# When the weights of the last stage are loaded: quarters in the last attention pass, pieces between products

**Profiler page.** How to read it: one execution, slowest core, us unless ns; L and a number is a source line. 1 busy time by engine, 2 the same in 40 slices (tenths; PEclk the granted TensorE clock), 3 DMA queues, 4 the chain that set the end, 5 groups by cost and what they waited for, 6 DMA issues and landing times.

```text
span 2707.4 us, 62941 instructions; the slowest of 8 cores (2682.4 to 2707.4 us)
## 1 busy us (share of the span) xinstructions
PE 2433.4 (90%) x23408; PEld 1632.5 (60%) x23408; DVE 916.6 (34%) x2319; ACT 1694.9 (63%) x1892; POOL 87.1 (3%) x178
## 2 busy tenths in 40 slices
PE   6998998977888888988988888888879979999998
PEld 3554554434555555555555555555468868888887
DVE  4766663145533332303212030300014552232222
ACT  4454451135789999999898989899924423333222
POOL 0000000110000000000000000000000000000000
PEclk9999999988999999999999999999989989999999
DMA  8899987945432332303100000000173342011000
GB/s 222 232 242 235 237 244 171 206 78 79 73 60 51 52 52 42 53 15 48 31 9 16 10 16 10 7 5 6 71 249 106 110 161 105 32 44 52 32 17 32
DMA packets 218627, 237.95 MB, mean 88 GB/s; under 512 B 110544, under 2 KB 193616, under 8 KB 209216
## 3 DMA queue, kind: packets, MB, share of 16 engines
q1 hardware_dynamic: 189200, 169.91, 22.2%
q0 software_dynamic: 29056, 63.85, 12.5%
q10 hardware_dynamic: 80, 0.16, 0.0%
HBM read 223.22 MB, written 73.20 MB: 109 GB/s over the span
## 4 chain that ended last, share of the span: by engine, by line
PE 50%; ACT 29%; DMA 6%; issue 6%; DVE 5%; SPq 4%; ACTq 1%; DVEq 0%; POOL 0%; POOLq 0%
ACT PT L955 28%; PE psS L1002 6%; PE pG L1386 6%; PE pZ L1409 4%; PE pU L1409 4%; PE pG L1300 4%; PE psS L1004 3%; DMA xq<-xb 3%; PE pU L1386 3%; PE psO L1020 3%; PE p_v L595 2%; PE pZ L1325 2%; SPq L403 2%; PE pU L1312 2%; PE psM L1040 1%
## 5 line engine op out<-in xcount | busy, mean ns | idle before, releaser
L955 ACT ACTIVATE PT<-psS 128x1024 bf16<-128x1024 f32 x1216 | 1164.7, 1012 | 126.3 <-PE psS L1004 97.5
L1002 PE MATMUL psS<-QA,KT 127*128 127x512 bf16 (+1 forms) x2176 | 668.2, 378 | 108.4 <-ACT PT L955 72.9
L1020 PEld LDWEIGHTS psO<-VAf,PT 128*128 128x128 bf16 x8704 | 410.4, 97 | 273.7 <-issue 23.8
L1020 PE MATMUL psO<-VAf,PT 128*128 128x65 bf16 x8704 | 443.8, 194 | 10.1 <-DVE OT L1134 7.0
L1134 DVE COPY OT<-psO 128x260 f32<-128x260 f32 x128 | 54.8, 428 | 813.9 <-PE psO L1020 803.5
L1002 PEld LDWEIGHTS psS<-QA,KT 127*128 127x128 bf16 (+1 forms) x2176 | 148.9, 96 | 212.2 <-issue 191.0
L494 DVE SCALAR_TENSOR_TENSOR uTw<-xq,gn,rs 128x512 bf16<-128x512 f32 x256 | 172.5, 746 | 134.7 <-ACT rs L459 127.8
L450 ACT ACTIVATE WQ<-xq 128x2048 bf16<-128x2048 f32 x64 | 121.2, 1911 | 116.4 <-DMA xq<-xb 115.0
L1575 DVE TENSOR_TENSOR GH<-yT 128x512 bf16<-128x512 bf16 x128 | 54.4, 425 | 316.5 <-ACT yT L1491 316.5
L1386 PE MATMUL pG<-u,W1m 128*128 128x256 bf16 x1376 | 158.5, 273 | 0.0
L1004 PE MATMUL psS<-uTw,ident 128*128 128x512 bf16 x384 | 149.5, 389 | 0.0
(11 more groups left out here) (216 smaller groups left out, 2808.1 us busy)
## 6 DMA issues: line engine op xcount, KB each, us to landing
xq<-xb SPq DMA_DIRECT2D x64, 1024.0 KB, 10.5
w_d<-w_m POOLq DMA_DIRECT2D x64, 256.0 KB, 4.9
xoE<-xT_own SPq DMA_DIRECT2D x8, 1024.0 KB, 5.7
W1m<-w_d POOLq DMA_DIRECT2D x2, 4096.0 KB, 25.0
ht_d<-xoE SPq DMA_DIRECT2D x8, 1024.0 KB, 5.4
KT<-w_d POOLq DMA_DIRECT2D x2, 4096.0 KB, 13.1
QA<-qn_d SPq DMA_DIRECT2D x88, 64.0 KB, 2.5
xoE<-ht_d SPq DMA_DIRECT2D x5, 1024.0 KB, 5.9
```

Of the source, the lines that this page charges most:

```text
L955: ACT.activation(probs(ps, pi), psS[q % 2][:, 0:ps.width(pi), :].rearrange("p a c -> p (a c)"), AF.Exp).then_inc(exp_done, 1)
L1002: mm = PE.matmul(psS[q % 2][:, h2, :], lhsT, rhs, start=True, stop=not biased)
L1020: mm = PE.matmul(psO[ps.idx % 2][:, 65 * h:65 * h + 65], pr[:, h2 * 512 + 128 * h:h2 * 512 + 128 * h + 128], v, start=(i == 0 and h == 0), ...
```

**Old kernel.**

| what | value |
|---|---|
| time, median of 3 runs | 2707.11 us (2707.09 to 2827.58) |
| profiled execution, its time | 2709.25 us |
| its span on core 5, the slowest | 2707.4 us |
| spans of the other cores | 2682.4 to 2703.8 us |
| TensorE busy | 2433.4 us (90%) |
| ScalarE busy | 1694.9 us (63%) |
| VectorE busy | 916.6 us (34%) |
| chain that ended last | TensorE 50%, ScalarE 29%, DMA 6%, issue 6% |
| start of the last stage | 1967 us from the start of the span |

**Reference program.**

```python
u = rms_norm(h, norm_mix_pre[l])
...
y = jax.nn.sigmoid(gate_a) * (o_a @ w_up_nsa[l]) + jax.nn.sigmoid(gate_b) * (o_b @ w_up_swa[l])
h = h + rms_norm(y @ w_out[l], norm_mix_post[l])
u = rms_norm(h, norm_mlp_pre[l])
f = jnp.square(jax.nn.relu(u @ w_mlp_in[l])) @ w_mlp_out[l]
h = h + rms_norm(f, norm_mlp_post[l])
```

**Patch.** The up and output weights are loaded by SP in four quarters of 1 MB during the last selected pass, each as soon as the scores that read that quarter of the keys are done, where POOL loaded them in one transfer at the start of `stage_ef`. The end of attention now waits for them. The first MLP weight is loaded in 8 pieces of 1 MB, each released by the count of finished up products, where two transfers of 4 MB followed directly on the up and output weights. At the start of `stage_ef` the load of the second token block stands ahead of that of the first attention output. The semaphore `wuo_in` is now declared for both stages.

```diff
@@ attention, sp
+                def wuo_load(c):
+                    SP.dma_start(out=KTf[:, S + 4096 * c:S + 4096 * c + 4096].rearrange("p (r n) -> p r n", r=4),
+                                 in_=wuo_d.ap()[:, 4 * c:4 * c + 4]).then_inc(wuo_in, 16)
+
...
                 for ps in plan.passes:
                     if ps.kind == "sel" and ps.g == 0 and ps.j + 2 < NOWN:
                         misc_load(ps.j + 2)
+                    if ps is plan.by["sel", NOWN - 1, 1]:
+                        SP.wait_ge(wuo_cast, 16 * 16)
+                        for c in range(4):
+                            SP.wait_ge(s_done, ps.p0 + 16 * c + 16)
+                            wuo_load(c)
...
                 SP.wait_ge(wg_in, 16)
+                SP.wait_ge(wuo_in, 64)
                 SP.wait_ge(uE0_in, 16)
@@ stage_ef, sp
+                u_load(1)
                 o_load(0)
-                u_load(1)
                 x_load(0)
@@ stage_ef, pool
-                POOL.wait_ge(wuo_cast, 16 * 16)
-                POOL.dma_start(out=KTf[:, S:2 * S].rearrange("p (r n) -> p r n", r=16), in_=wuo_d.ap()).then_inc(wuo_in, 16)
-                POOL.wait_ge(wuo_in, 16)
                 POOL.wait_ge(w1_cast, 32 * 16)
-                for q in range(2):
-                    POOL.dma_start(out=W1m[:, 4 * q:4 * q + 4, :], in_=w1_d.ap()[:, 4 * q:4 * q + 4, :]).then_inc(w1m_in, 16)
+                for kc in range(8):
+                    POOL.wait_ge(up_mm, 6 * kc + 2)
+                    POOL.dma_start(out=W1m[:, kc, :], in_=w1_d.ap()[:, kc, :]).then_inc(w1m_in, 16)
@@ stage_ef, pe
-                PE.wait_ge(wuo_in, 16)
+                PE.wait_ge(wuo_in, 64)
...
-                PE.wait_ge(w1m_in, 32)
+                PE.wait_ge(w1m_in, 128)
```

More of the change, by code:

```diff
@@ L250, in build @@
         wg_cast, wuo_cast, w1_cast, w2_cast = sem("wg_cast"), sem("wuo_cast"), sem("w1_cast"), sem("w2_cast")
-        wg_in, tab_cast, uE0_in = sem("wg_in"), sem("tab_cast"), sem("uE0_in")
+        wg_in, wuo_in, tab_cast, uE0_in = sem("wg_in"), sem("wuo_in"), sem("tab_cast"), sem("uE0_in")
         stage_end = sem("stage_end")
@@ L1201, in stage_ef @@
             outv = out.ap().rearrange("(c p) t -> p c t", p=128)
-            w1m_in, wuo_in = sem("w1m_in"), sem("wuo_in")
+            w1m_in = sem("w1m_in")
             w2m_in = [sem("w2m_lo_in"), sem("w2m_hi_in")]
```

**After the run.** About level: a run takes 0.45% less time than it did.

| | before | after |
|---|---|---|
| time, median of 6 runs | 2707.1 us | 2696.5 us |
| ratio | | 0.9955, 95% interval 0.9939 to 0.9971 |
| profiled execution, its span | 2707.4 us (core 5) | 2692.3 us (core 2) |
| first gate product to first MLP product, mean of 8 cores | 269.3 us | 256.4 us |
| first MLP product to the end, every core | 472.5 to 472.6 us | 472.5 us |

What follows compares the result with a forecast made beforehand. TensorE, waiting for transfers at the start of the last stage, was taken as the bound. Removing two waits and their slow products, 6.0 + 2.7 + 4.5 + 1.3 = 14.5 us, was to give 2692.6 us, range 2687 to 2700.

Steps and rivals of the forecast that it cites:

- The bound: Start of the last stage: TensorE is the bound engine and waits for transfers that queue behind weights.
- The two waits and the slow products behind them: Early last stage: second-block wait 6.0 us, its slow products 2.7; third-block wait 4.5, its slow products 1.3; sum 14.5 us.
- What frees the second block: Start of last stage: with quarters loaded earlier and the second block first in its queue, its 6.0 us wait goes.
- What frees the third block: Later in the last stage: the third block no longer shares DMA engines with the MLP weight; its 4.5 us wait goes.
- No cost at the end of attention: End of attention: the last quarter of the up and output weights lands before the stage ends, at no cost.
- Nothing is handed back downstream: Rest of the last stage: it is TensorE work, so the whole 14.5 us gain is kept.
- counter-case: Last stage: weight pieces meeting attention-output loads, plus slower loads elsewhere, cost some 2 us in each of seven blocks; time 2707 us.
- The size: Whole kernel: a gain of 14.5 us, to 2692.6 us, range 2687 to 2700; within 2% has chance 0.98.

**Why the prediction was right, and where it was not.**

The kernel became 0.45% faster, 12.2 us by the ratio, because the third token block of the last stage (512 KB) no longer lands together with the first MLP weight. In the kernel before it was caught by the two 4 MB transfers of that weight and landed some 31 us after its issue, 9 us late on average: the weight was issued before the block's queue was empty, on four cores 0.7 to 1.2 us ahead of the block, on the other four 1.8 to 3.2 us behind it but while the residual block in front of it was still under way. Once the weight flowed, the DMA engines moved one packet of 0.5 KB from the block's queue for each packet of the weight, 29 KB on average (212 and 212 in 21 us on one core). In the changed kernel the first piece of the weight is issued 11 us behind the block, and the block lands after 4 to 5 us. In a kernel that differs from the changed one only in the weight, loaded whole in two transfers, moving the whole weight from 0.5 us behind the block's load to 1.25 us ahead of it, all else equal, moved the block's landing from 7.4-9.5 us (four cores read) to 24.5-26.6 us after its issue, and the gate stretch (from a core's first gate product to its first MLP product, mean over cores, 269.3 us in the kernel before) from 253.2 us (the same four cores) to 263.9 us (264.2 us on those four).

- **The bound.** TensorE stands for transfers at the head of the last stage, and nothing else there is in its way: right. Every us by which the gate products came earlier reached the end; the MLP behind it took 472.5 us in every kernel.
- **The two waits and the slow products behind them, 6.0 + 2.7 + 4.5 + 1.3 = 14.5 us.** As a total this held: both waits went, and on the mean of all cores they had been worth 14.9 us. As a sum of four terms it was wrong. The wait for the second block is not a gain of its own: with the order alone changed in the kernel before, it vanished, the wait for the third block grew from 8.7 to 13.9 us, and the time stayed the same (ratio 1.0005). The third block's landing was set by the transfers and not by TensorE, so time won ahead of it is waited away. Its wait had to go for any of the 14.5 us to count.
- **What frees the second block.** The prediction gave the credit to two parts together: the up and output weights loaded in quarters before the stage, and the second block's load put ahead of the attention output. Either is enough: with the quarters taken back no core waited for it (gate stretch 257.8 us), with the order put back none did either (257.1 us), against 256.4 us with both.
- **What frees the third block.** The prediction said that it had to share the DMA engines with the MLP weight, and that it would come free once it met no weight. It did come free, but sharing alone was not the fault: with the quarters and the new order, the weight loaded whole, 0.5 us behind the block, left it unharmed, and the gate stretch was 253.2 us (the changed kernel has 256.6 us on the same four cores; the ratios to the kernel before, 0.9917 with an interval of 0.9894 to 0.9939 and 0.9955 with 0.9939 to 0.9971, point the same way and touch). Nor was the backlog alone the fault: with the up and output weights back in one transfer at the start of the stage and the MLP weight in pieces, the block landed after 5.2 to 10.3 us. It takes a large weight that begins to flow while much of the block's queue still waits; on the core whose rows the prediction read, the block had been issued 2.6 us ahead of the weight, but behind the residual block, and took 31.4 us. The step that failed is reading the cause from the overlap, and not from what stood in front of the block when the weight came.
- **No cost at the end of attention, which now waits for the quarters.** Right: 8.97 us from the last value product to the first gate product, 8.94 us before.
- **Nothing is handed back downstream.** This step missed, and the prediction's own counter-case (pieces of the MLP weight that meet the load of an attention output) named the place: the sixth piece is released by the same up product as the attention output of the fifth block. It cost 0.4 + 2.0 us of waits and 0.3 us of slow products on average, 6.2 us on the slowest core (1.46 + 3.26 + 1.49). With the pieces released at other up products these waits were gone and the stretch was 253.7 us. The counter-case put 2 us on each of seven blocks; it was one block of eight, and the second piece, released together with the attention output of the second block, stopped one core for 0.22 us.
- **The size.** 2692.6 us was forecast and 2696.5 us measured. Of the 14.5 us forecast, 12.9 us were found in the gate stretch and 12.2 us by the ratio; the late waits and their slow products, 2.7 us, which the sum put at nothing, are more than that miss, since the two early waits were worth 0.4 us more than forecast and 0.7 us of the gain was not traced. What is left of the distance to 2696.5 us is within the scatter with which the cores reach the last stage, 20 us wide within one execution.

Open: the pieces alone in the kernel before were not tried, nor the quarters alone, so it is not shown what either brings without the other parts. Nor is it shown why the stretch with the weight issued ahead of the block grew by 10.7 us when its waits and slow products account for 8.9 us (7.3 us of waits and 1.6 us of slow products).

**What to carry to other kernels.**

When two waits of one engine are both ended by transfers from the same backlog, do not add them: removing the first only lengthens the second, until the transfer that lands last is moved. Issue the small load that is needed soon ahead of the large one that is needed late, and with nothing in front of it in its own queue (here half a microsecond was enough); cutting the large one into pieces was then not needed, and pieces tied to a steady count can meet the loads of the block loop, as the sixth did here. Judge a change of this size by the stretch that it touches on all cores, since the time of the slowest core carries the scatter of everything ahead.

**What the runs showed of the hardware.**

- A load of 512 KB in small rows, issued 1.25 us behind 8 MB in large rows from another queue, landed after 24.5 to 26.6 us on all eight cores; issued 0.5 us ahead of them, after 7.4 to 9.5 us on the four that were read; alone, after 4 to 5 us. Issued ahead of the large pair but behind 1 MB in its own queue, it took 29.6 to 32.7 us.
- While two queues had work, the engines moved packets from them one for one, 29 KB on average in one and 0.5 KB in the other: 174 packets (5.18 MB) from one and 174 (0.09 MB) from the other in the same 12 us, and 212 (6.42 MB) and 212 (0.11 MB) in 21 us of another kernel. The Trainium skill ("DMA: Bandwidth & Descriptors", section "Queues, rings and completion order") says that an engine drains a whole packet from one queue before it switches; the trace agrees, in packets as the profile counts them.
- A single piece of 1 MB, issued among two loads of 256 KB, lengthened the second from 3.3-5.3 to 7.1-9.3 us and the 1 MB store behind it from 5.3-7.1 to 9.2-11.2 us (eight cores).
- Idle time costs TensorE twice when it lasts: behind stops of 4.5 to 15 us the next 16 products took 3.2 to 3.6 us instead of 1.91 us, at a granted clock that had fallen from 2.4 to 1.2 GHz (0.50 over the 3.57 us behind a stop of 11.4 us). The Trainium skill ("TensorE: Matmul & The Clock Gate", section "Part 1: The HAM clock gate") says that the clock is gated by how busy the engine has been; the slow products behind the stops, and the full speed where the stops are gone, agree.
